# One Square activation over four channel slices, placed behind the last scan, instead of four activations

### What is the reference?

```python
a = jnp.exp(log_a)
b_in = jnp.sqrt(-jnp.expm1(2.0 * log_a)) * (i * xc)
A, Hc = lax.associative_scan(linear_scan_combine, (a, b_in), axis=1)
h_l = Hc + A * h0[:, None]
...
h_l = h_l * lax.rsqrt(jnp.mean(h_l * h_l, axis=-1, keepdims=True) + EPS) * W['g_lru_out'][l].astype(f32)
y_l = h_l * jax.nn.gelu(yg.astype(f32))
```

### Which lines change?

For the first four tiles the four Square activations of a tile (two ahead of `act_lru_gelu` 0 and 1 of the next tile, two behind them) become one activation over 4x512 elements per partition. It stands behind the two Gelus, ahead of `act_lru_copy` 3, and waits for the scan of slice 3. For the fifth tile the four squares of 80 elements become one of 4x80. The labels of slices 0 to 2 point at the same activation, so that all who waited for a slice's square wait for it.

```diff
-    def act_lru_square(l, t, cc):
+    def act_lru_square(l, t):
         c0, n = TILES[t]
-        act.wait_ge(dve.done, dve.at("h", l, t, cc))
+        act.wait_ge(dve.done, dve.at("h", l, t, 3))
         act.wait_ge(pe.done, pe.at("py", l, t, 3))
-        act.e.activation(out=xn[:, 4 + cc, c0:c0 + n], in_=gi[:, cc, 0:n], func=AF.Square).then_inc(
-            act.done, act.tick("sqh", l, t, cc))
+        act.e.activation(out=xn[:, 4:8, c0:c0 + n], in_=gi[:, :, 0:n], func=AF.Square).then_inc(
+            act.done, act.tick("sqh", l, t, 3))
+        for cc in range(3):
+            act.note("sqh", l, t, cc)
...
             if t > 0:
-                act_lru_square(l, t - 1, 0)
-                act_lru_square(l, t - 1, 1)
                 act_lru_gelu(l, t, 0)
                 act_lru_gelu(l, t, 1)
-                act_lru_square(l, t - 1, 2)
-                act_lru_square(l, t - 1, 3)
+                act_lru_square(l, t - 1)
             act_lru_copy(l, t, 3)
...
-        for cc in range(4):
-            act_lru_square(l, NTL - 1, cc)
+        act_lru_square(l, NTL - 1)
         act_lru_root(l, NTL - 1)
```

### What did one profiled run look like?

The page is one execution under the profiler, slowest core; times in us unless marked ns, Lnnn a source line. Parts: engine busy times, 40 slices in busy tenths (PEclk is TensorE's granted clock), DMA queues, the critical chain, the costliest instruction groups (busy, mean ns, idle before and its releaser), DMA issues.

```text
span 2864.5 us, 41163 instructions; the slowest of 8 cores (2861.1 to 2864.5 us)
## 1 busy us (share of the span) xinstructions
PE 2611.6 (91%) x14608; PEld 1241.8 (43%) x14608; DVE 1375.4 (48%) x2413; ACT 840.0 (29%) x1422; POOL 341.2 (12%) x458
## 2 busy tenths in 40 slices
PE   2999999899866999999999999998977779999997
PEld 1444444345423444444444444443443334444443
DVE  1444242666577544533353243246666764453426
ACT  2401101345466421111231111133546654011013
POOL 0000000034354000000000000001334420000000
PEclk8999999999878999999999999999988889999998
DMA  9143040200400522422212122120031041331203
GB/s 176 51 60 45 8 67 12 38 1 2 80 1 17 108 45 60 81 53 37 45 23 45 21 46 45 23 45 5 1 53 28 1 89 32 73 83 44 45 1 123
DMA packets 36598, 129.76 MB, mean 45 GB/s; under 512 B 8496, under 2 KB 8880, under 8 KB 28720
## 3 DMA queue, kind: packets, MB, share of 16 engines
q0 software_dynamic: 16640, 90.86, 19.6%
q1 hardware_dynamic: 19760, 36.27, 4.1%
HBM read 199.99 MB, written 17.98 MB: 76 GB/s over the span
## 4 chain that ended last, share of the span: by engine, by line
PE 78%; DVE 8%; issue 5%; ACT 4%; DMA 2%; POOL 2%; DVEq 0%; ACTq 0%; SPq 0%; POOLq 0%
PE ps L485 22%; PE ps L490 22%; PE ps L511 22%; PE ps L563 4%; DMA x<-xT 2%; PE ps L589 2%; PE ps L425 2%; DVE l_xc L1487 2%; PE ps L752 2%; DVE l_gi L1513 1%; DVE xn L1165 1%; POOL xn L1711 1%; PE ps L529 1%; PE ps L712 1%; POOL l_hgl L1731 1%
## 5 line engine op out<-in xcount | busy, mean ns | idle before, releaser
L485 PE MATMUL ps<-xn,r 128*128 128x512 bf16 (+1 forms) x3520 | 706.9, 344 | 9.4 <-DVE xn L1165 7.1
L1188 DVE TENSOR_TENSOR f_h<-f_sg,ps 128x512 bf16<-128x512 f32 (+1 forms) x440 | 262.1, 597 | 924.4 <-PE ps L490 845.3
L490 PE MATMUL ps<-xn,r 128*128 128x512 bf16 (+1 forms) x3520 | 705.1, 344 | 0.0
L851 ACT ACTIVATE f_sg<-ps 128x512 f32<-128x512 f32 (+1 forms) x440 | 230.6, 525 | 1436.4 <-PE ps L485 1317.6
L511 PE MATMUL ps<-f_h,f_r 128*128 128x512 bf16 (+1 forms) x3520 | 639.1, 344 | 3.7 <-DVE f_h L1188 1.9
L1204 DVE SCALAR_TENSOR_TENSOR x<-ps,x 128x512 f32<-128x512 f32 (+1 forms) x640 | 376.0, 599 | 243.5 <-PE ps L511 236.4
L485 PEld LDWEIGHTS ps<-xn,r 128*128 128x128 bf16 x3520 | 303.9, 98 | 342.9 <-issue 20.0
L490 PEld LDWEIGHTS ps<-xn,r 128*128 128x128 bf16 x3520 | 306.5, 98 | 332.2
L511 PEld LDWEIGHTS ps<-f_h,f_r 128*128 128x128 bf16 x3520 | 302.2, 98 | 337.2 <-issue 4.9
L1165 DVE SCALAR_TENSOR_TENSOR xn<-x,vec,rs 128x512 bf16<-128x512 f32 (+1 forms) x240 | 147.1, 653 | 39.7 <-ACT rs L827 39.7
L563 PE MATMUL ps<-xn,r 128*128 128x512 bf16 (+1 forms) x640 | 128.5, 354 | 32.2 <-DVE h_vw L1325 15.5
(11 more groups left out here) (181 smaller groups left out, 1938.2 us busy)
## 6 DMA issues: line engine op xcount, KB each, us to landing
r<-wgu POOLq DMA_DIRECT2D x44, 1024.0 KB, 15.8
f_r<-wdn POOLq DMA_DIRECT2D x44, 512.0 KB, 10.0
x<-xT SPq DMA_DIRECT2D x4, 2048.0 KB, 17.7
r<-win POOLq DMA_DIRECT2D x8, 1024.0 KB, 16.1
s_F<-sCT SPq DMA_DIRECT2D x16, 512.0 KB, 4.9
oCT<-s_F SPq DMA_DIRECT2D x16, 512.0 KB, 3.4
yT<-x SPq DMA_DIRECT2D x4, 2048.0 KB, 8.8
r<-sCT POOLq DMA_DIRECT2D x4, 1024.0 KB, 15.7
```

Source lines behind the costliest of these rows:

```text
L485: i = pe.e.matmul(pg[:, 0:n], lhsT=wt[:, kc, jj * 128:(jj + 1) * 128], rhs=xn[:, kc, c0:c0 + n], start=(kc == 0), stop=(kc == NKC - 1))
L490: i = pe.e.matmul(pu[:, 0:n], lhsT=wt[:, kc, 256 + jj * 128:256 + (jj + 1) * 128], rhs=xn[:, kc, c0:c0 + n], start=(kc == 0), stop=(kc == ...
L851: act.e.activation(out=sg[u % 2][:, 0:n], in_=ps[(b0 + 2 * u) % 7][:, 0:n], func=AF.Silu).then_inc(act.done, act.tick("sg", l, f, g, u))
L1188: dve.e.tensor_tensor(out=hg[:, jl, c0:c0 + n], in0=sg[u % 2][:, 0:n], in1=ps[(b0 + 2 * u + 1) % 7][:, 0:n], op=ALU.mult).then_inc(dve.don ...
```

### How long did it take before?

| | |
|---|---|
| time, median of 3 runs | 2866.05 us (2865.55 to 2866.61) |
| profiled execution, its own time | 2865.61 us |
| span of its slowest core | 2864.5 us (cores: 2861.1 to 2864.5) |
| PE busy | 2611.6 us, 91% |
| DVE busy | 1375.4 us, 48% |
| ACT busy | 840.0 us, 29% |
| POOL busy | 341.2 us, 12% |
| squares of h (line 1076) | 40: 32 of 128x512, 8 of 128x80 |

### What did the forecast say?

The prediction took the recurrence stage's chain of waits through scan 3, Square and copy of slice 3 as the bound, not TensorE. Eight boundaries at 1.27 us add 10.2 us, nothing counted at the last tile: 2876.0 us, range 2872.0 to 2879.5.

### What happened to the run time?

Run time stayed within half a per cent, up by 0.43%.

The changed kernel is slower: the ratio to the kernel before is 1.0043, with a 95% interval of 1.0029 to 1.0057. On 2866.33 us that is 12.3 us (8.3 to 16.3). Its undisturbed runs took 2876.80, 2879.12 and 2879.55 us; runs in which one die's clock was held down are left out on both sides. The execution that was profiled took 2876.80 us, against 2865.61 us before.

A forecast was written before the change was run, and what follows sets the result against it.

The forecast's parts named there:

- the forecast's term: At four tile boundaries in each of two layers, the longer Square delays the copy of slice 3: 8 x 1.27 = 10.2 us.
- The chain runs from scan 3 through the Square and the copy of slice 3: Recurrence stage: waits run from a tile's last scan through ScalarE's Square and copy to conv, casts, gate matmuls, next scans.
- 1536 elements more cost 1.27 us: Square ahead of the copy of slice 3: 2048 elements instead of 512, at about 0.83 ns each, add about 1.27 us.
- Eight times, 10.2 us: The 1.27 us shift comes at four tile boundaries in each of two layers, 10.2 us in all.
- The 30 ScalarE instructions saved are worth nothing: ScalarE, recurrence stage: instructions go only from time spent waiting for scans anyway; the first two Gelus just move further ahead.
- Nothing to be gained at the last tile: Behind the last tile, one Square saves perhaps 0.35 us of 0.75, but ScalarE waits for TensorE's sum anyway; counted as nothing.
- The way to the other side, GpSimd's work setting the pace and hiding the shift: At most boundaries GpSimd's casts and Gelu gating set the pace, hiding part: about 2870 us, no change; within 0.2%, chance 0.09.

### Why was the prediction right?

The forecast was slower, 2876.0 us within 2872.0 to 2879.5 us. The ratio gives 2866.33 x 1.0043 = 2878.7 us, inside the range, but close to its upper end; the ratio's interval reaches 2882.7 us. The mechanism was the one forecast. That the time stayed inside the range owes something to luck: about 2.5 of the 12.3 us are not the forecast's term, and the forecast had no term for them.

The main cause of the outcome is that the merged Square, four slices long, stands on ScalarE between the last scan of a tile and the copy of slice 3 of the next tile. It delays that copy by 1.28 us (1.82 us from the Square's start to the copy's, against 0.54 us) at each of four boundaries in each of two layers. The eight boundaries together grew by 9.76 us in the traces. With all four squares kept separate in the very same place, the kernel took 0.9999 times the time of before, and the boundaries grew by 0.09 us. With two Squares of two slices, the copy came 0.42 us later than before, and the eight boundaries grew by 3.20 us. The stage's loss follows the length of the Square that is left behind scan 3. The whole time follows it less closely: the two Squares cost 1.0023, or 6.6 us, twice what their boundaries give, and where the rest comes from is only partly known.

Point by point:

- *The chain runs from scan 3 through the Square and the copy of slice 3.* It held. VectorE's wait for the copy grew from 1.04 to 2.32 us, GpSimd's from 5.92 to 7.19 us, so neither had work to do ahead of it. The sum over the squares is not what waits: in the changed kernel it began 10.4 us after the Square had ended.
- *1536 elements more cost 1.27 us.* Measured 1.28 us. Squares of 512, 1024 and 2048 elements took 0.63, 1.06 and 1.91 us, a straight line of 0.83 ns an element. The Trainium skill, "ScalarE: Activation LUTs", section "What ACT_TABLE_LOAD costs", gives 186 ns and 0.833 ns an element for an activation without pointer operands, and an overlap of 93 ns back to back. The trace agrees: an estimate by that rule gives 0.61 us for 512 elements, measured were 0.63 us, and the copy starts 0.09 us before the Square's end.
- *Eight times, 10.2 us.* The boundaries gave 9.76 us: seven at 1.22 to 1.29 us and one at 1.01 us.
- *The 30 ScalarE instructions saved are worth nothing.* It held. ScalarE is busy 2.7 us less, and waits longer for scans ahead of its squares, 57.1 us instead of 48.6 us.
- *Nothing to be gained at the last tile.* It held. The one Square there was forecast to be perhaps 0.35 us shorter than the four and is 0.28 us shorter, and the wait for TensorE behind it 0.28 us longer.
- *The way to the other side, GpSimd's work setting the pace and hiding the shift,* did not come about: GpSimd waited for the copy 5.92 us even before the change.

Averaged over the eight cores, the two recurrence stages grew by 10.1 us (from the first tile's copy of slice 3 to the second FFN's first matmul), against the forecast's 10.2 us, and the spans by 9.2 us. The boundaries do not give all of the 11.3 us by which the span of the slowest core grew. That core (2) needed 1.9 us more at the end of the first layer's recurrence, 24.38 us from the last copy of slice 3 to the last Square, against 22.47 us on core 1; cores 0 and 4 show the same. Two cores of the kernel before have such a stretch in the second layer (24.44 us against 22.78 us), so it is not put down to the change.

Moving the merged Square behind the copy did not recover the time of before (1.0027). On the core that was read it regained some 3 us a layer in the stage, but some 1.6 us a layer were still lost against before: with the copy early, conv 2 ran beside GpSimd's casts (3.71 us instead of 2.46 us), and an output projection ran at half the clock. These two were read from the trace and not separated by a run. That the Square ahead of the copy is what costs rests on the boundaries and on the runs with four Squares and with two, not on this one.

### What carries over to other kernels?

Merging instructions saves their fixed cost on the engine (here 2.7 us of ScalarE time for 30 instructions), but the merged one starts when the last of its inputs is there, and all of its length then lies between that input and whatever stands next in order. Where an engine is idle waiting for staggered producers, small pieces fill waits for free; count only what stands behind the last producer. Before an instruction is moved out of the way of another, ask which engine then starts early, and what it will run beside.

### What did the runs show of the hardware?

- TensorE's clock had fallen after long waits, and the matmuls behind them ran at half. In the kernel with the Square behind the copy, TensorE idled 3.52 us for ScalarE, ran two matmuls and idled 2.38 us; over 846.0 to 852.9 us the granted clock was then 0.50, the lower of its two levels of 1.2 and 2.4 GHz, and four matmuls of 512 columns took 1.86 us. In the kernel before it idled 4.73 us, ran twelve matmuls, eight of them at 1.91 us for four, and idled 0.67 us; then the clock was 0.97 and four took 1.02 us. The last wait does not decide this: in the changed kernel, with twelve matmuls in between, it was 1.92 us, and the four behind it also took 1.02 us, at a granted clock of 1.00 (core 4, 845.7 to 849.9 us).
- The 1.9 us stretch at the end of the recurrence is the same projection at either level. From the last copy of slice 3 to the last Square of the first layer in the changed kernel, the delayed core 2 (925.0 to 949.4 us) had a mean granted clock of 0.80, and core 1 (926.4 to 948.9 us), which was not delayed, 0.92.
  TensorE has the same 90 records in both and is busy 2.33 us longer in the first. Its timeline shows where, first core 2, then core 1:

```profile
930.80 1.87 PE L752 MATMUL ps<-m_mixin,r 128*128 128x512 bf16 x4 [1.01 <-ACT l_glb L1027]
932.47 1.91 PE L752 MATMUL ps<-xn,r 128*128 128x512 bf16 x4
...
932.21 1.02 PE L752 MATMUL ps<-m_mixin,r 128*128 128x512 bf16 x4 [1.44 <-ACT l_glb L1027]
933.07 1.03 PE L752 MATMUL ps<-xn,r 128*128 128x512 bf16 x4
```

  The delayed core had the shorter wait, 1.01 us against 1.44 us. On core 1 the clock had already risen within the eight matmuls ahead of the wait (1.90 us for the first four, 1.54 us for the next), on core 2 it had not (1.90 and 1.91 us). In the second layer of the kernel before, cores 1 and 2 both waited 1.31 us, and the four matmuls behind it took 1.86 us on one and 1.02 us on the other. Why it rises earlier on one core than on another, these runs do not show.
- VectorE's conv steps slow down beside GpSimd's casts: 3.71 us for three beside them, 2.46 us alone. In the kernel before, conv 3, which runs beside the casts, took 3.61 us. The Trainium skill, "SBUF — State Buffer", section "SBUF: two separate sides", says that a VectorE operation with two SBUF inputs and a GpSimd operation that reads SBUF exclude each other on a shared pair of ports. The trace agrees as far as it goes: 1.25 us were added beside two casts of 1.62 us together.
